# One ring of weight pieces for all second-layer side stages of a decoder step

### Which function is being tuned?

```python
def odd_prompt(x, w_in, w_out):                   # the second layer's mixer; odd_sample is alike, with a cache
    q, k, v = odd_project(x, pos, w_in)           # x @ w_in (1024 x 3072), rope on q and k
    for window, dil in DIL_CONFIGS: ...           # banded attention, merged by denominators
    return o.reshape(B, T, ODD_MIX) @ w_out, jnp.stack([k, v], axis=2)

def peer_ffn(x, w_q, sub_keys, u, v):
    q = (xt @ w_q).reshape(n, PEER_HEADS, 2, PEER_QDIM // 2)      # w_q 1024 x 2048
    s = jnp.einsum('nhcd,hckd->nhck', q, sub_keys)                # two top-16 lists, then the top 16 pairs
    ...
    a = gelu(einsum('nhkd,nd->nhk', u[eidx], x)); y = einsum('nhk,nhkd->nd', gate * a, v[eidx])

for layer in range(DEPTH):
    y = layer_norm(ALPHA * y + mixer(y)); y = layer_norm(ALPHA * y + peer_ffn(y))
```

### Which lines change?

One `WeightStream` with four buffers of 1 MB, at one place in SBUF, carries every piece of `odd_w_in`, `odd_w_out` and `peer_w_q` of all three tiles, in the order of their use. When TensorE has used piece g, piece g + 4 is loaded, whichever stage it belongs to. The samples' attention keeps its cache in the same room, so `odd_w_out` of that tile is held back until the cache has been read. The keys of the second layer's router are loaded and transposed once, ahead of tile 0's rotation, instead of once in each tile. The wait for the stores moves from the rotating stage to the transposing stage behind it. `project_out_streamed` does what `project_out_and_norm` does for one tile, from the stream.

```diff
+class WeightStream:
+    SLOTS = 4
+    def load(self, sp, g):
+        dst, src = self.pieces[g](self.slot(g))
+        sp.dma_start(dst, src).then_inc(self.landed[g % self.SLOTS], 16)
+
+    def load_behind(self, sp, g):
+        sp.wait_ge(self.taken, g + 1)
+        ahead = g + self.SLOTS
+        if ahead < len(self.pieces) and not any(g < held <= ahead for held in self.held):
+            self.load(sp, ahead)
+
+    def await_piece(self, pe, g):
+        pe.wait_ge(self.landed[g % self.SLOTS], 16 * (g // self.SLOTS + 1))
...
-def project_wide(k, name, w, groups, out, wbuf, t, banks):
+def project_wide(k, name, w, groups, out, stream, t, banks):
...
-    @stage.on("early loads")
-    def _(sp):
-        for i in range(slots):
-            load(sp, i)
-
     @stage.on("sync")
     def _(sp):
-        for i in range(slots, len(pieces)):
-            sp.wait_ge(piece_done, i - slots + 1)
-            load(sp, i)
+        for i in range(len(pieces)):
+            stream.load_behind(sp, place + i)
...
(project_quarters, which does this for the samples, in the same way)
...
@@ rotate_and_store, rotate_and_store_quarters
-        k.wait_for_stores(sp)
     return stage
+
+def stores_end_beside(k, stage):
+    stage.on("sync")(k.wait_for_stores)
+    return stage
...
+def project_out_streamed(k, name, catT, w, gain, bias, stream, gb, z, stats, t, banks, held_for=None):
+    base = stream.append([...])
+    if held_for:
+        stream.held.append(base)
...
+    if held_for:
+        @stage.on("early loads")
+        def _(sp):
+            for sem, n in held_for:
+                sp.wait_ge(sem, n)
+            for i in range(2):
+                stream.load(sp, base + i)
+
+    @stage.on("sync")
+    def _(sp):
+        if held_for:
+            for i in range(2, pieces):
+                stream.load(sp, base + i)
+        sp.dma_start(gb[:, 0, :], gain.partition_broadcast(128)).then_inc(row_landed, 16)
+        sp.dma_start(gb[:, 1, :], bias.partition_broadcast(128)).then_inc(row_landed, 16)
+        for i in range(pieces):
+            stream.load_behind(sp, base + i)
...
@@ dilated_tile
+            if first:
+                    @stages[-1].on("early loads")
+                    def _(sp):
+                        for g in range(stream.SLOTS):
+                            stream.load(sp, g)
+                        sp.dma_start(keys[:, :, :], a["peer_sub_keys"][1].rearrange("h c k d -> k (h c) d")).then_inc(keys_in, 16)
+                    stages.append(transposes(k, name + "_keys", [...], SIDE_BANKS, waits=((keys_in, 16),)))
...
+            stages.append(stores_end_beside(k, turned))
...
@@ late_routing
-            turned = turn_keys(k, name + "_keys", a["peer_sub_keys"][1], keys, keysT, SIDE_BANKS)
-                stages = [turned,
-                          project_wide(k, name + "_q", a["peer_w_q"][1], ((0, 2 * PH * 128),), lambda j: rows[0:r, 512 * j:512 * (j + 1)],
-                                       wbuf, t, SIDE_BANKS),
+                stages = [project_wide(k, name + "_q", a["peer_w_q"][1], groups, lambda j: rows[0:r, 512 * j:512 * (j + 1)],
+                                       stream, t, SIDE_BANKS),
```

More of the change, by code:

```diff
@@ L526, in project_rows, with __init__, append, slot @@
     return stage
-def project_wide(k, name, w, groups, out, wbuf, t, banks):
[L533 to L536, removed]
+class WeightStream:
+    SLOTS = 4
+    def __init__(self, k, buf):
+        self.buf, self.pieces, self.held = buf, [], []
+        self.landed = [k.sem(f"stream_landed{i}") for i in range(self.SLOTS)]
+        self.taken = k.sem("stream_taken")
+    def append(self, makers):
+        first = len(self.pieces)
+        self.pieces += makers
+        return first
+    def slot(self, g):
+        return self.buf[:, g % self.SLOTS, :]
+    def load(self, sp, g):
[8 more added lines that the diff above has]
+        pe.wait_ge(self.landed[g % self.SLOTS], 16 * (g // self.SLOTS + 1))
+def wide_pieces(w_v, groups):
+    pieces = []
+    for at, width in groups:
+        n_c = 2048 // width
+        for c0 in range(0, KC, n_c):
+            pieces.append(lambda dst, c0=c0, n_c=n_c, at=at, width=width: (
+                dst.rearrange("p (c n) -> p c n", n=width), w_v[:, c0:c0 + n_c, at:at + width]))
+    return pieces
+def project_wide(k, name, w, groups, out, stream, t, banks):
+    nc, r = k.nc, ROWS[t]
+    place = stream.append(wide_pieces(w.rearrange("(c p) n -> p c n", p=128), groups))
+    v_out, s_out = [k.sem(name, n) for n in ("v_out", "s_out")]
     pieces, ticks, jobs, after = [], [], [], []
@@ L580, in _ @@
                 if i != begun:
-                    pe.wait_ge(landed[i % slots], 16 * (i // slots + 1))
+                    stream.await_piece(pe, place + i)
                     begun = i
                 last = nc.tensor.matmul(k.bank(banks[job])[0:r, :], k.xT[:, chunk, cols(t)],
-                                        wbuf[:, i % slots, width * c + 512 * j:width * c + 512 * (j + 1)],
+                                        stream.slot(place + i)[:, width * c + 512 * j:width * c + 512 * (j + 1)],
                                         start=(chunk == 0), stop=(chunk == KC - 1))
                 if c == n_c - 1 and j == width // 512 - 1:
-                    last.then_inc(piece_done, 1)
+                    last.then_inc(stream.taken, 1)
             yield
@@ L594, in take_out @@
                     job, ready = rest
-                    eng.wait_ge(piece_done, ready)
+                    eng.wait_ge(stream.taken, place + ready)
                     copy(out(jobs[job][1]), k.bank(banks[job])[0:r, :]).then_inc(done, 1)
@@ L601, in project_wide, with project_quarters @@
     return stage
[L604 to L610, removed]
+def project_quarters(k, name, w, groups, leaves, stream, banks):
+    nc = k.nc
+    base = stream.append(wide_pieces(w.rearrange("(c p) n -> p c n", p=128), groups))
+    v_out, s_out = [k.sem(name, n) for n in ("v_out", "s_out")]
     pieces, ticks, after = [], [], []
@@ L649, in _ @@
                 if i != begun:
-                    pe.wait_ge(landed[i % slots], 16 * (i // slots + 1))
+                    stream.await_piece(pe, base + i)
                     begun = i
@@ L653, in _ @@
                     last = nc.tensor.matmul(k.bank(banks[g])[NS * q:NS * (q + 1), 0:n], k.xT[:, chunk, SMP],
-                                            wbuf[:, i % slots, width * c + n * q:width * c + n * (q + 1)],
+                                            stream.slot(base + i)[:, width * c + n * q:width * c + n * (q + 1)],
                                             start=(chunk == 0), stop=(chunk == KC - 1), skip_group_check=True)
                 if c == n_c - 1:
-                    last.then_inc(piece_done, 1)
+                    last.then_inc(stream.taken, 1)
             yield
@@ L974, in _ @@
                 yield
+    return stage
+def project_out_streamed(k, name, catT, w, gain, bias, stream, gb, z, stats, t, banks, held_for=None):
+    nc, r, pieces = k.nc, ROWS[t], KC // 2
+    w_v = w.rearrange("(c p) n -> p c n", p=128)
+    base = stream.append([lambda dst, i=i: (dst.rearrange("p (c n) -> p c n", n=D), w_v[:, 2 * i:2 * i + 2, :]) for i in range(pieces)])
+    if held_for:
+        stream.held.append(base)
+    row_landed, variance, rooted, gathered, normed = [
+        k.sem(name, n) for n in ("rows_landed", "variance", "rooted", "quarters_out", "tile_normed")]
+    stage = Stage(k, 2 * pieces + 3, 1.2)
+    stage.weights[2 * pieces:] = [3.5] * 3
+    x, z, stats = k.x[0:r, t, :], z[0:r, :], stats[0:r, :]
+    if held_for:
[13 more added lines that the diff above has]
+        for i in range(pieces):
+            stream.load_behind(sp, base + i)
+    @stage.on("tensor")
+    def _(pe):
+        for i in range(pieces):
+            stream.await_piece(pe, base + i)
+            w_i = stream.slot(base + i).rearrange("p (c n) -> p c n", n=D)
+            for h in range(2):
+                for q in range(4 if t == 2 else 0):
+                    last = nc.tensor.matmul(k.bank(banks[0])[NS * q:NS * (q + 1), 0:256], catT[:, 2 * i + h, SMP],
+                                            w_i[:, h, 256 * q:256 * (q + 1)],
+                                            start=(i == 0 and h == 0), stop=(i == pieces - 1 and h == 1), skip_group_check=True)
+                for c in range(0 if t == 2 else 2):
+                    last = nc.tensor.matmul(k.bank(banks[h])[0:r, :], catT[:, 2 * i + c, cols(t)], w_i[:, c, 512 * h:512 * (h + 1)],
+                                            start=(i == 0 and c == 0), stop=(i == pieces - 1 and c == 1))
+                if h == 1:
+                    last.then_inc(stream.taken, 1)
+                yield
+        for _ in range(3):
+            yield
+    @stage.on("vector")
+    def _(dve):
+        for _ in range(2 * pieces):
+            yield
+        dve.wait_ge(row_landed, 32)
+        if t == 2:
+            dve.wait_ge(gathered, 1)
+            mixed = z
```

(91 more changed lines are left out.)

10 lines of the change are left out of this document (3 added, 7 removed).

### Where does the old version spend its time?

How to read it: one execution, slowest core, us unless ns; L and a number is a source line. 1 busy time by engine, 2 the same in 40 slices (tenths; PEclk the granted TensorE clock), 3 DMA queues, 4 the chain that set the end, 5 groups by cost and what they waited for, 6 DMA issues and landing times.

```text
span 2322.6 us, 19944 instructions
## 1 busy us (share of the span) xinstructions
PE 1751.0 (75%) x6115; PEld 832.9 (36%) x6115; DVE 1459.7 (63%) x3290; ACT 558.8 (24%) x1747; POOL 720.6 (31%) x612
## 2 busy tenths in 40 slices
PE   7998577947787788577887696769765678667676
PEld 5564355622232322233332233334321445323221
DVE  1554513668877754776489636844984556557965
ACT  1011420022332221332222212422221222122221
POOL 0022000035444432334254412333441223233352
PEclk9985668979999999898998898889986777778988
DMA  6222016069999999899999997989999998899997
GB/s 220 93 91 59 1 58 196 1 267 421 421 408 421 421 409 419 342 419 413 418 421 392 390 420 293 364 349 392 415 380 386 361 348 334 345 379 390 387 393 299
DMA packets 152163, 750.89 MB, mean 323 GB/s; under 512 B 22092, under 2 KB 54744, under 8 KB 72056
## 3 DMA queue, kind: packets, MB, share of 16 engines
q0 software_dynamic: 84480, 608.21, 64.8%
q1 hardware_dynamic: 67576, 141.41, 16.7%
HBM read 743.96 MB, written 5.60 MB: 323 GB/s over the span
## 4 chain that ended last, share of the span: by engine, by line
DMA 26%; PE 21%; DVE 19%; issue 6%; ACT 2%; POOL 1%; SPq 1%; PEldq 1%; PEld 1%; DVEq 1%; ACTq 0%; POOLq 0%
DMA uv<-in_experts_dram,slots 16%; PE ps L2458 12%; DVE uv L2366 6%; PE ps L583 3%; PE ps L1106 2%; DMA last_w<-in_odd_w_in_dram 2%; DMA sample_cache<-in_odd_w_in_dram 2%; DMA sample_w<-in_peer_w_q_dram 1%; POOL uv L2348 1%; DMA first_w<-in_odd_w_in_dram 1%; PEldq L2494 1%; DVE route_s L2201 1%; PE ps L1078 1%; ACT diag L2434 1%; DMA out_dil_p_dram<-dil_val 1%
## 5 line engine op out<-in xcount | busy, mean ns | idle before, releaser
L2458 PE MATMUL ps<-uv,diag 128*128 128x512 f32 (+1 forms) x1880 | 990.1, 669 | 264.1 <-ACT diag L2434 200.2
L2348 POOL DMA_INDIRECT uv<-in_experts_dram,slots x576 | 688.0, 1194 | 1414.2 <-PE ps L2458 1012.8
L2366 DVE CUSTOM_DVE_ANT_0 uv<-uv,x 128x1024 f32<-128x1024 f32 x512 | 622.8, 1225 | 312.1 <-DMA uv<-in_experts_dram,slots 251.2
L2458 PEld LDWEIGHTS ps<-uv,diag 128*128 128x128 f32 (+1 forms) x1880 | 356.7, 202 | 815.8 <-issue 482.4
L2412 ACT ACTIVATE gelu<-dot 128x2 f32<-128x2 f32 x288 | 58.5, 203 | 1103.5 <-DVE dot L2366 1103.2
L2434 ACT ACTIVATE diag<-const,wgt 128x128 f32<-128x128 f32 (+1 forms) x470 | 164.9, 387 | 9.6
L2421 ACT ACTIVATE wgt<-gate,gelu 128x1 f32<-128x1 f32 x576 | 137.9, 286 | 42.5 <-SPq L2564 16.3
L2380 DVE SCALAR_TENSOR_TENSOR acc<-uv,wgt,acc 128x1024 f32<-128x1024 f32 x101 | 129.5, 1282 | 0.8 <-ACT wgt L2421 0.8
L2366 DVE CUSTOM_DVE_ANT_0 uv<-uv,xs 128x1024 f32<-128x1024 f32 x64 | 78.1, 1227 | 74.1 <-DMA uv<-in_experts_dram,slots 72.7
L583 PE MATMUL ps<-last_w,xT 128*128 128x512 f32 x160 | 77.1, 625 | 13.7 <-DMA last_w<-in_odd_w_in_dram 11.4
L583 PE MATMUL ps<-first_w,xT 128*128 128x512 f32 x160 | 75.0, 605 | 2.4 <-DMA first_w<-in_odd_w_in_dram 2.1
(11 more groups left out here) (427 smaller groups left out, 1777.6 us busy)
## 6 DMA issues: line engine op xcount, KB each, us to landing
sample_cache<-in_cache_dil_kv_dram SPq DMA_DIRECT2D x64, 256.0 KB, 7.5
cache<-in_even_w_in_dram SPq DMA_DIRECT2D x12, 1024.0 KB, 6.7
first_w<-in_odd_w_in_dram SPq DMA_DIRECT2D x12, 1024.0 KB, 11.2
last_w<-in_odd_w_in_dram SPq DMA_DIRECT2D x12, 1024.0 KB, 12.2
sample_cache<-in_odd_w_in_dram SPq DMA_DIRECT2D x12, 1024.0 KB, 15.5
uv<-in_experts_dram,slots POOLq DMA_INDIRECT x576, 11.2
uv<-in_peer_w_q_dram SPq DMA_DIRECT2D x8, 1024.0 KB, 12.6
first_w<-in_peer_w_q_dram SPq DMA_DIRECT2D x8, 1024.0 KB, 10.5
```

Source lines behind the costliest of these rows:

```text
L2348: self.k.nc.gpsimd.indirect_dma_start(out=self.uv[:, s % RING, :], out_offset=None, in_=self.table, in_offset=bass.IndirectOffsetOnAxis(ap ...
L2366: ins = nc.vector.tensor_tensor_reduce(self.uv[:, s % RING, 0:D], self.uv[:, s % RING, 0:D], x, 1.0, 0.0, ALU.mult, ALU.add, self.dot[:, g ...
L2458: last = nc.tensor.matmul(k.bank(c)[0:m, :], self.diag[:, s % RING, 0:m], self.uv[:, s % RING, D + 512 * c:D + 512 * (c + 1)], start=(j == ...
```

### What were the times without the change?

| what | before |
|---|---|
| median time of 3 runs | 2321.46 us (2307.71 to 2321.72) |
| span of the profiled execution (page) | 2322.6 us |
| PE busy | 1751.0 us, 75% |
| DVE busy | 1459.7 us, 63% |
| ACT busy | 558.8 us, 24% |
| POOL busy | 720.6 us, 31% |
| DMA | 750.89 MB, mean 323 GB/s |
| expert rows (software queue) | 608.21 MB, 64.8% of 16 engines |
| other transfers (hardware queue) | 141.41 MB, 16.7% of 16 engines |

### Did it help?

The edit saved 1.2% of the run time.

The changed kernel takes 2293.86 us (median of 4 runs, 2289.07 to 2295.74), the kernel before 2321.11 us in the same comparison. The ratio is 0.9884, 95% interval [0.9854, 0.9914]: 27 us less.

A forecast was written before the change was run, and what follows sets the result against it. The prediction took the DMA, nearly all expert-row gathers, as the bound. Its terms, 20 us last tile, 8 us samples, 5 us keys and 5 us first tile and between, gave 2321 - 38 = 2283 us, range 2250 to 2315 us.

The forecast's parts named there:

- The DMA bounds the kernel, so waits of 62.7 us cannot all come back: Last tile and samples: four waits of 14.50, 10.82, 17.53 and 19.88 us, not all recoverable because gathers share the DMA engines.
- Idle DMA time tells how much comes back: 20 us in the last tile: Last prompt tile's mixer, 1300 to 1600 us: idle DMA time is the bound, 20 us of it counted as recovered.
- the 25.5 us that it counted between 1300 and 1600 us: Idle DMA time in that stretch, from shares of 0.92 and 0.93 against 1.01: (0.09 + 0.08) x 150.
- 8 us in the samples' part, as cached attention stays: Samples, 1900 to 2050 us: 8 us recovered of 24 us idle DMA, since cached attention with short loads remains.
- Two key loads less are 5 us at 417 GB/s: Router keys: dropping two 1 MB loads saves 5 us at the DMA rate of 417 GB/s.
- 5 us in the first tile and the stretches between: First tile's mixer and the stretches between, nearly saturated: 5 us gain added as an estimate.
- Rival: prefetched pieces stand ahead of stores and gathers, and stalls move to the expert rows (2328 us): DMA queues: gathers land later, freed waits return as row waits plus store waits, about 2328 us; no chance of its own given.

### Why was the prediction right in direction and size, and where it was not?

The prediction said 2283 us (2250 to 2315), 38 us less than before; measured were 2293.9 us, 27 us less.

The main cause of the gain is one moved wait. In the kernel before, the queue engine awaited the landing of the key and value stores at the end of the rotating stage, and all engines met only after that. With this wait alone moved behind the transposes of q and k the kernel took 2304.2 us, ratio 0.9923 [0.989, 0.9956], 16 of some 26 us; put back alone in the changed kernel it made 2308.4 us, ratio 0.9951 [0.9931, 0.997], 14 us slower. At the last tile TensorE stood idle for 13.85 us and VectorE for 8.89 us until the wait ended, GpSimd issued no gather for 13.23 us, and the DMA share fell to 0.20 in the 10 us about the end of the wait; with the wait moved, the next stage's transposes ran during the store and the share there was 0.98.

Point by point:

- *The DMA bounds the kernel, so waits of 62.7 us cannot all come back.* Right: 27 us came back, and in the last tile the DMA share went from 0.92 to 1.00 in 1300 to 1450 us, which leaves nothing more to gain there.
- *Idle DMA time tells how much comes back: 20 us in the last tile.* Right in rule and near in size. Its mixer became 26.5 us shorter between the same expert gathers and the routing behind it 6.3 us longer: 20.2 us (20.9 us in a second trace of the changed kernel). What the prediction did not see is whose idle time it was: 8.4 of the 25.5 us that it counted between 1300 and 1600 us lay in the 22 us from the store on, where the DMA share was 0.63, and 0.99 with that wait alone moved.
- *8 us in the samples' part, as cached attention stays.* This term was too small: 19.4 us between the same gathers, 15.1 us in the second trace. The samples' output projection, fed before through two buffers, took 23.4 us before and 8.3 us after; but with no load across a stage border it took 9.3 us and the stretch 473.2 us instead of 462.0 us, so it is only a part.
- *Two key loads less are 5 us at 417 GB/s.* This step failed. With the keys turned once as the only change the kernel took 2323.4 us, ratio 1.0008 [0.9987, 1.0029]. Bytes less in a saturated stream were counted as time. In that trace the last tile became 7.3 us shorter, but the samples' window became 7.0 us longer: the expert steps that had filled the keys' stage moved into the attention and projection stages, 59 instead of 55 gathers there.
- *5 us in the first tile and the stretches between.* This failed as well: the first tile's mixer got 2.3 us longer, 4.5 us in the second trace. The key turning that moved there is not the reason, since with the keys turned in each tile again it took 345.3 us, and 345.6 us in the changed kernel. The cause stays open.
- *Rival: prefetched pieces stand ahead of stores and gathers, and stalls move to the expert rows (2328 us).* It did not decide the outcome, but it is real in part, and the sum had no term for it. With the ring as the only change (keys in each tile, stores awaited at once) the kernel took 2319.2 us, ratio 0.9988: the samples' keys landed in 21.1 us instead of 11.2 us behind the prefetched pieces, and the first tile's mixer took 356.1 us instead of 343.4 us. There VectorE waited 121.3 us for rows instead of 112.6 us. But with the store wait moved as well those waits were 123.2 us and the mixer took 345.3 us: the ring and the early wait cost this time together.

So the total came near partly by luck: the samples' term was 7 to 11 us too small, and the terms for the keys and the first tile, 10 us together, had nothing behind them.

The prediction priced the store wait at 10.82 us of 62.7 us, for one tile; the rest of that sum were waits for weights and keys, so the prefetch had the leading part. It should have priced the wait by what stood still: all engines, the expert chain, and then the gathers. The stretches around the three such waits shrank by 19 to 23 us in each pair of kernels that differ in this alone; over whole mixers 6 to 10 us of it were left in the last tile, and 7 to 11 us in the first tile where the ring was there too. With the wait as the only change 16 us came back, of which the trace, taken from an execution of 2317.4 us, shows 7 us; where the other 9 us came back is not shown. The prefetch and the single key turn bring 8 to 11 us, and only together; by what mechanism is read from single traces and not settled.

That a store is a long wait fits the Trainium skill, "DMA: Bandwidth & Descriptors", section "Anatomy of one DMA — SWDGE (gpsimd) path": the semaphore fires only when the last byte is confirmed in the target memory. For DMAs issued from GpSimd the section fits about 2 us fixed and the bytes at 436 GB/s; taken over to this store, which SyncE issues, that would be an estimated 3.2 us for 512 KB. Here the landing took 10.82 us beside saturated gathers, and the measurement decides. The same page, section "Queues, rings and completion order", says that an engine of the DMA takes descriptors in the order of their ring; the keys' 21.1 us behind prefetched pieces agree with that.

### What carries over to other kernels?

Look for waits that a queue engine makes just before all engines meet: such a wait costs every engine, and moving it one stage on, where its result is first needed, may be worth more than a deeper prefetch (here one moved wait 16 us, the ring alone none). Look for its price behind it: the wait itself stood beside a busy DMA, and the hole came when the gathers in flight had landed. Where side work is spread over a fixed number of main steps, removing a side stage does not remove its steps; they go to the stages that are left, so price what they cost there. Put transfers that are needed soon ahead of prefetched ones in a queue, or take them away, before the prefetch is made deeper (here the samples' keys landed in 21.1 us instead of 11.2 us; no run put them ahead).

### What did the runs show of the hardware?

A 512 KB store landed in 10.8 us, and in 11.4 us in the kernel with its wait moved, while the DMA engines had a share of 0.88 to 1.00; the wait moved, but the landing did not become shorter. A DMA share of 0.88 with 360 GB/s stood beside 8 us (1424 to 1432 us) in which TensorE, VectorE and ScalarE did next to nothing: the gathers and loads already issued kept the DMA busy through the stall. The hole came behind it, with a share of 0.01 and 3 GB/s from 1432 to 1438 us, when all three were at work again. So here the stall of the engines stands in the DMA share only once it is over. The idle time showed in the granted clock too: 0.50 of full speed (1.2 GHz) in those 8 us of an idle TensorE, after 0.83 in the 10 us from 1410 us on in which it was busy for 7.27 us. It was still 0.52 from 1432 to 1438 us, where TensorE was busy throughout, and 1.00 from 1438 to 1442 us.
